# Recurrent gates, causal masks, head norms and rounds of a two-block model on one core

**Profile.** One profiled execution on the slowest core, in us unless ns is written; L12 is line 12 of the kernel. 1 busy time (PEld: TensorE's weight loads), 2 busy tenths in 40 slices (PEclk: granted clock), 3 DMA queues, 4 the chain that ended last, 5 costly groups with the idle time before them and its releaser, 6 DMA issues.

```text
span 3124.5 us, 43146 instructions
## 1 busy us (share of the span) xinstructions
PE 2783.2 (89%) x16738; PEld 2402.2 (77%) x16738; DVE 1641.1 (53%) x2311; ACT 1112.1 (36%) x1266; POOL 1117.4 (36%) x841
## 2 busy tenths in 40 slices
PE   7799998878999999999897699887786799999986
PEld 3687886656778878788796599887675699999985
DVE  1531327644531334213354552369884789888883
ACT  0321213221321223212233343443342377777752
POOL 0554542103454544445341378767455000000021
PEclk6899999988999999999998799988898799999997
DMA  9322223553222222222223344433233399999970
GB/s 366 113 105 94 94 82 126 193 198 121 81 94 86 103 89 76 94 95 104 82 95 125 135 151 173 162 122 121 95 109 129 133 361 354 360 354 362 357 283 18
DMA packets 69952, 499.63 MB, mean 160 GB/s; under 512 B 7664, under 2 KB 9072, under 8 KB 9520
## 3 DMA queue, kind: packets, MB, share of 16 engines
q1 hardware_dynamic: 67680, 492.86, 42.7%
q10 hardware_dynamic: 2128, 4.68, 0.4%
HBM read 496.47 MB, written 1.05 MB: 159 GB/s over the span
## 4 chain that ended last, share of the span: by engine, by line
PE 67%; DVE 10%; issue 9%; POOL 9%; ACT 2%; DMA 0%; DVEq 0%; POOLq 0%; ACTq 0%
PE bank L317 21%; PE bank L319 21%; PE bank L318 21%; POOL wlo L260 9%; DVE tmp L1797 1%; PE bank L408 1%; PE bank L1064 1%; PE bank L2251 0%; DVE small L1108 0%; PE bank L624 0%; PE bank L697 0%; DVE xm L1131 0%; ACT tmp L1759 0%; DVE xm L1130 0%; DVE h L658 0%
## 5 line engine op out<-in xcount | busy, mean ns | idle before, releaser
L260 POOL TENSOR_TENSOR wlo<-raw,whi 128x512 fp32r<-128x512 f32 x836 | 1116.9, 1368 | 1976.5 <-ACT whi L294 1889.3
L317 PE MATMUL bank<-xm,whi 128*128 128x512 f32 (+1 forms) x2432 | 845.6, 348 | 101.3 <-POOL wlo L260 38.4
L294 ACT CAST whi<-raw 128x2048 fp32r<-128x2048 f32 x206 | 392.8, 1908 | 1318.4 <-PE bank L319 1273.7
L318 PE MATMUL bank<-xm,whi 128*128 128x512 f32 (+1 forms) x2432 | 836.3, 344 | 0.0
L319 PE MATMUL bank<-xm,wlo 128*128 128x512 f32 (+1 forms) x2432 | 835.5, 344 | 0.0
L317 PEld LDWEIGHTS bank<-xm,whi 128*128 128x128 f32 x2432 | 475.7, 196 | 165.7 <-issue 50.7
L318 PEld LDWEIGHTS bank<-xm,whi 128*128 128x128 f32 x2432 | 476.5, 196 | 49.1 <-issue 0.2
L319 PEld LDWEIGHTS bank<-xm,wlo 128*128 128x128 f32 x2432 | 475.5, 196 | 50.0
L270 DVE TENSOR_TENSOR wlo<-raw,whi 128x2048 fp32r<-128x2048 f32 x141 | 323.2, 2292 | 40.4 <-ACT whi L310 40.4
L880 DVE TENSOR_TENSOR work<-work,bank 128x512 f32<-128x512 f32 (+1 forms) x88 | 54.6, 620 | 533.8 <-ACT work L865 533.8
L317 PE MATMUL bank<-whi,hid 128*128 128x256 f32 x1024 | 296.3, 289 | 7.5 <-DVE bank L2333 7.4
(11 more groups left out here) (354 smaller groups left out, 3618.5 us busy)
## 6 DMA issues: line engine op xcount, KB each, us to landing
raw<-stream SPq DMA_DIRECT2D x422, 1024.0 KB, 4.8
tmp<-stream SPq DMA_DIRECT2D x48, 1024.0 KB, 4.8
h<-x_t ACTq DMA_DIRECT2D x1, 2048.0 KB, 9.7
out<-work ACTq DMA_DIRECT2D x1, 1024.0 KB, 4.8
work<-constants ACTq DMA_DIRECT2D x1, 320.0 KB, 3.0
tmp<-constants ACTq DMA_DIRECT2D x1, 256.0 KB, 3.4
work<-constants ACTq DMA_DIRECT2D x1, 256.0 KB, 2.7
work<-p_t ACTq DMA_DIRECT2D x1, 256.0 KB, 2.7
```

Of the source, the lines that this page charges most:

```text
L260: last = nc.gpsimd.tensor_tensor(wlo[:, at, part], raw[:, slot, part], whi[:, at, part].bitcast(F32), ALU.subtract)
L294: nc.scalar.copy(whi[:, wslot(n, slot), :], raw[:, slot, :]).then_inc(hi_done, 1)
L317: pe.matmul(out, w_hi, x_hi, start=start, stop=False, skip_group_check=True)
L318: pe.matmul(out, w_hi, x_lo, start=False, stop=False, skip_group_check=True)
```

**Starting point.**

- median of three runs: 3123.24 us
- profiled execution: 3126.33 us
- its span: 3124.5 us
- mean granted TensorE clock: 0.929 of full speed
- TensorE busy (matmul): 2783.2 us, 89%
- VectorE busy: 1641.1 us, 53%
- ScalarE busy: 1112.1 us, 36%
- GpSimd busy: 1117.4 us, 36%
- DMA: 499.63 MB, mean 160 GB/s

**Computes.**

```python
h = rmsnorm(x, g_mix)
q, k, v, xr, gr, ga, gb = split(h @ w_in)
lam = exp(sum(lam_q1 * lam_k1)) - exp(sum(lam_q2 * lam_k2)) + lam_init

# differential attention, 8 heads, two score maps of 64 columns each, values of 128
s = where(kpos <= qpos, einsum(q, k) * scale, neg)
pr = softmax(s)
a = pr[:, :, 0] - lam * pr[:, :, 1]
o = rmsnorm(a @ v, g_subln, 1e-5) * (1 - lam_init)      # norm over a head's 128 columns
attn_branch = o @ w_attn_br

# recurrent unit
xc = causal_depthwise_conv(xr, w_conv, b_conv)
r, ig = sigmoid(xc @ w_rg + b_rg), sigmoid(xc @ w_ig + b_ig)
log_a = -8 * r * softplus(-lru_lambda)
a = exp(log_a)
u = sqrt(-expm1(2 * log_a)) * (ig * xc)
hr = scan(h_t = a_t * h_{t-1} + u_t)
lru_branch = (hr * gelu(gr)) @ w_lru_br

x = x + (sigmoid(ga) * attn_branch + sigmoid(gb) * lru_branch) @ w_out
```

**Modification.** In `qkv` the factor sqrt(1 - a^2) is made from tanh of half the exponent and (1 + a), so the reciprocal on VectorE and the wait of the square roots for it are gone; VectorE multiplies by (1 + a) behind the roots instead. In `diff_attention` TensorE adds the triangular mask to the scores with one more matmul a block, the masked block of keys is left out of scores, exponentials, differences, transposes and values, ScalarE reads scores from PSUM, and the order on TensorE is changed. Squares of the heads are summed by TensorE to two columns for 128 tokens, the roots and reciprocals are taken on 16 columns and spread by TensorE. In `mix` ScalarE rounds the high parts that VectorE rounded before, and the sigmoids of the branch gates stand there. The core of the diff:

```diff
# qkv
-    nc.scalar.activation(t8[:, kb, :], r8[:, kb, :], ACT.Tanh, scale=neg_sp[:, kb:kb + 1])
+    nc.scalar.activation(t8[:, kb, :], r8[:, kb, :], ACT.Tanh, scale=half_sp[:, kb:kb + 1])
...
-    act.wait_ge(lru_ratio.sem, kb + 1)
-    nc.scalar.activation(t8[:, kb, :], t8[:, kb, :], ACT.Sqrt).then_inc(lru_sqrt.sem, 1)
+    nc.scalar.activation(t8[:, kb, :], t8[:, kb, :], ACT.Sqrt, scale=-1.0).then_inc(lru_sqrt.sem, 1)
...
-    for kb in range(KD):
-        dve.wait_ge(lru_tanh.sem, KD + kb + 1)
-        run(nc.vector.tensor_scalar(ratio[:, :], t8[:, kb, :], -1.0, 1.0, ALU.mult, ALU.add))
-        run(nc.vector.reciprocal(ratio[:, :], ratio[:, :]))
-        nc.vector.scalar_tensor_tensor(out=t8[:, kb, :], in0=t8[:, kb, :], scalar=-2.0, in1=ratio[:, :],
-                                       op0=ALU.mult, op1=ALU.mult).then_inc(lru_ratio.sem, 1)
-        run(nc.vector.tensor_tensor(i8[:, kb, :], i8[:, kb, :], h[:, kb, spare], ALU.mult))
+    run(nc.vector.tensor_copy(mask_ident, ident), nc.vector.tensor_copy(mask_tri, cst("tri_f", 128)))
+    run(*[nc.vector.tensor_tensor(i8[:, kb, :], i8[:, kb, :], h[:, kb, spare], ALU.mult) for kb in range(KD)])
     for kb in range(KD):
         dve.wait_ge(lru_sqrt.sem, kb + 1)
+        run(nc.vector.scalar_tensor_tensor(out=t8[:, kb, :], in0=r8[:, kb, :], scalar=1.0, in1=t8[:, kb, :],
+                                           op0=ALU.add, op1=ALU.mult))
# diff_attention, TensorE
-    last = mm3(pe, ps(2 * (i % 2) + c)[:, q * 256:q * 256 + 256], dq[0][r, i, at], dq[1][r, i, at],
-               dk[0][r, i, :], dk[1][r, i, :], True)
+    out = ps(2 * (i % 2) + c)[:, q * 256:q * 256 + (q + 1) * P]
+    mm3(pe, out, dq[0][r, i, at], dq[1][r, i, at],
+        dk[0][r, i, 0:(q + 1) * P], dk[1][r, i, 0:(q + 1) * P], True)
+    last = pe.matmul(out[:, q * P:q * P + P], mask_ident, mask_tri, start=False, stop=True, ...)
...
     for i in range(8):
         if i < 7:
             scores(i + 1)
-        pe.wait_ge(s["df_prob"], i + 1)
...
         c_unit(pe, n, n % RING, [ps(7)[:, b * 256:b * 256 + 256] for b in range(2)], lat)
+        pe.wait_ge(s["df_prob"], i + 1)
...
+        for at, (b, q) in enumerate(blocks_kept):      # (0, 0), (0, 1), (1, 1)
+            last = pe.transpose(ps(4)[:, at * P:at * P + P], dsm(i)[:, q, 0, b * P:b * P + P], ident)
+        if i >= 1:
+            values(i - 1)
+        if i >= 2:
+            head_squares(pe, i - 2)
# diff_attention, VectorE
-    run(nc.vector.tensor_copy(tmp[:, 2 * (i % 2):2 * (i % 2) + 2, :], pair(i % 2)[:, :, :]))
-    for q in range(2):
-        for c in range(2):
-            own = m[:, q, c, q * P:q * P + P]
-            run(nc.vector.tensor_tensor(own, own, cst("tri_f", 128), ALU.add))
-    run(nc.vector.memset(m[:, 0, :, P:2 * P], MASKED))
-    run(nc.vector.tensor_reduce(small[:, 4:8].rearrange("p (q c) -> p q c", q=2), m, AX_X, ALU.max))
+    run(*[nc.vector.tensor_reduce(small[:, 4 + 2 * q:6 + 2 * q],
+                                  pair(i % 2)[:, :, q * 256:q * 256 + (q + 1) * P], AX_X, ALU.max) for q in range(2)])
# diff_attention, ScalarE
-        split_next(act, n, n % RING, (n + ADA_TILES) // RING)
         act.wait_ge(tile_used, n + 1)
         nc.scalar.copy(dst, ps(7).rearrange("p (a b) -> p a b", a=2)).then_inc(s["ab_done"], 1)
+        if i >= 2:
+            square_head(act, i - 2)
+        split_next(act, n, n % RING, (n + ADA_TILES) // RING)
-    for gates in (r8, i8):
-        nc.scalar.activation(gates, gates, ACT.Sigmoid)
-    for c in range(4):
-        act.wait_ge(s["df_out"], 2 * c + 2)
-        nc.scalar.activation(pairs(c), h[:, 2 * c:2 * c + 2, spare], ACT.Square).then_inc(s["df_sq"], 1)
# mix, ScalarE
-    plain_splits(act, t0, t1)
+    def high_part(i, src):
+        k = i % KD
+        nc.scalar.copy(xm[:, 0, k, spare if KD <= i < 2 * KD else lat], src).then_inc(xm_h.sem, 1)
+    act.wait_ge(tile_used, t0)
+    for k in range(2):
+        high_part(k, g8[:, k, :])
+    square_head(act, 6)
+    square_head(act, 7)
+    act.wait_ge(df["df_ms"].sem, KD)
+    for odd in range(2):
+        last = nc.scalar.activation(head_root[:, 8 * odd:8 * odd + 8], ps(2 * odd)[:, P:P + 16:2], ACT.Sqrt, ...)
+    last.then_inc(df["df_std"].sem, 1)
+    for k in range(2, KD):
+        high_part(k, g8[:, k, :])
+    for gates in (r8, i8):
+        nc.scalar.activation(gates, gates, ACT.Sigmoid).then_inc(df["ab_done"].sem, 1)
+    splits = [(n, n % RING, (n + ADA_TILES) // RING) for n in range(t0, t1)]
+    split_next(act, *splits[0])
+    for k in range(KD):
+        if k % 2 == 0:
+            act.wait_ge(xm_f.sem, b_sum + k + 2)
+        high_part(KD + k, h[:, k, spare])
+    for at in splits[1:7]:
+        split_next(act, *at)
+    for k in range(KD):
+        act.wait_ge(xm_f.sem, b_sum + KD + k + 1)
+        high_part(2 * KD + k, r8[:, k, :])
+        if k == 1:
+            split_next(act, *splits[7])
+    for at in splits[8:]:
+        split_next(act, *at)
```

More of the change, by code:

```diff
@@ L124, in program @@
         ones_one = sb("ones_one", [P, SEQ])
-        ratio = sb("ratio", [P, SEQ])
+        head_sq = sb("head_sq", [P, SEQ])
         eps = sb("eps", [P, 3])
@@ L480, in linked, with run @@
         def linked(eng, link):
-            def run(ins):
-                ins.then_inc(link.sem, 1)
-                link.n += 1
+            def run(*several):
+                for ins in several:
+                    ins.then_inc(link.sem, 1)
+                link.n += len(several)
                 eng.wait_ge(link.sem, link.n)
@@ L1528, in program @@
         dv = [flat_hid[a][:, 2 * KD * SEQ:3 * KD * SEQ].rearrange("p (t c) -> p t c", t=2) for a in range(2)]
-        neg_sp, neg_lam, sub_gain = small[:, 48:56], small[:, 40:41], small[:, 41:42]
+        neg_sp, half_sp, neg_lam, sub_gain = small[:, 48:56], small[:, 24:32], small[:, 40:41], small[:, 41:42]
         lru_conv, gelu_sq, gelu_in, gelu_act, gelu_out, gates_done, xc_split = (
@@ L1603, in vector @@
                 run(nc.vector.tensor_scalar(neg_sp, neg_sp, -LRU_C, None, ALU.mult))
+                run(nc.vector.tensor_scalar(half_sp, neg_sp, 0.5, None, ALU.mult))
                 run(nc.vector.tensor_scalar(sub_gain, v("g_subln"), 1.0 - LAM_INIT, None, ALU.mult))
@@ L1628, in lru_in @@
             return Stage(tensor, vector, scalar)
-        qkv_evac, lru_tanh, lru_ratio, lru_sqrt, lru_prod = (sig(n) for n in ("qkv_evac", "lru_tanh", "lru_ratio", "lru_sqrt",
-                                                                            "lru_prod"))
+        qkv_evac, lru_tanh, lru_sqrt = (sig(n) for n in ("qkv_evac", "lru_tanh", "lru_sqrt"))
+        mask_ident, mask_tri = xm[:, 0, 3, SEQ:SEQ + P], xm[:, 0, 3, SEQ + P:TOK]
         def qkv():
@@ L1653, in scalar @@
                 for kb in range(KD):
-                    nc.scalar.activation(t8[:, kb, :], r8[:, kb, :], ACT.Tanh, scale=neg_sp[:, kb:kb + 1])\
+                    nc.scalar.activation(t8[:, kb, :], r8[:, kb, :], ACT.Tanh, scale=half_sp[:, kb:kb + 1])\
                         .then_inc(lru_tanh.sem, 1)
@@ L1700, in program, with head_squares, square_head @@
         df = {n: sig(n) for n in ("df_scores", "df_max", "df_exp", "df_prob", "df_turned", "df_split", "df_pv", "df_sq",
-                                  "df_ms", "df_std", "df_out", "ab_done")}
+                                  "df_ms", "df_std", "df_inv", "df_wide", "df_out", "ab_done")}
+        head_root, head_inv = small[:, 24:40], small[:, 0:16]
+        blocks_kept = [(0, 0), (0, 1), (1, 1)]
+        def head_squares(pe, i):
+            pe.wait_ge(df["df_sq"].sem, i + 1)
+            for t in range(2):
+                at = P + 2 * (i // 2 * 2 + t)
+                last = pe.matmul(ps(2 * (i % 2))[:, at:at + 2], head_sq[:, t * P:t * P + P], ones_one[:, 0:2], start=True, stop=True)
+            last.then_inc(df["df_ms"].sem, 1)
+        def square_head(act, i):
+            act.wait_ge(df["df_out"].sem, i + 1)
+            if i >= 1:
+                act.wait_ge(df["df_ms"].sem, i)
+            nc.scalar.activation(head_sq[:, :], h[:, i, spare], ACT.Square).then_inc(df["df_sq"].sem, 1)
         def diff_attention():
@@ L1707, in diff_attention @@
             s = {n: x.sem for n, x in df.items()}
-            pt = [xm[:, a, 0:2, spare] for a in range(2)]
+            pt = [xm[:, a, 0:3, SEQ:SEQ + P] for a in range(2)]
             def tensor(pe):
@@ L1712, in scores @@
                     if i >= 2:
-                        pe.wait_ge(s["df_max"], i - 1)
+                        pe.wait_ge(s["df_exp"], 4 * (i - 1))
                     for q in range(2):
@@ L1717, in scores, with values @@
                             r = slice(c * 64, c * 64 + 64)
-                            last = mm3(pe, ps(2 * (i % 2) + c)[:, q * 256:q * 256 + 256], dq[0][r, i, at], dq[1][r, i, at],
-                                       dk[0][r, i, :], dk[1][r, i, :], True)
-                    last.then_inc(s["df_scores"], 1)
```

(153 more changed lines are left out.)

**Outcome.** New time over old: 0.9954, so close to no change.

The changed kernel takes 3106.32 us (median of 7 runs, 3102.15 to 3115.88), the kernel before 3121.93 us in its 7 runs (3113.85 to 3127.72). The ratio is 0.9954, with a 95% interval of 0.9935 to 0.9973: faster by 15.6 us, where 51 us were forecast. The profiled execution took 3110.24 us and has a span of 3108.4 us.

What follows compares the result with a forecast made beforehand. TensorE was taken to wait in turn for split tiles held up behind VectorE, for VectorE in the attention, and at the end and mix. Gains of 15 + 26 + 8 + 2 = 51 us of 3123 gave 3072 us, range 3056 to 3095.

Steps and rivals of the forecast that it cites:

- 73.5 were forecast: Attention, to the last product of the gate tiles: 99.5 us before, with a forecast gain of 26 us.
- Ahead of the query, key and value tiles 15 us: Before these tiles: TensorE's 17.7 us idle shrinks as VectorE's reciprocal rounds go and square roots start at once; 15 us gained.
- VectorE ends close behind: Ahead of the attention: VectorE keeps scan, products and evacuations, some 57 us of work, so the gain is taken as 15 us.
- TensorE becomes the bound in the attention: Attention: VectorE, busy 72 of 80.7 us before, falls to about 5 us a head, leaving TensorE as the bound.
- About 9 us a head: Attention on TensorE: 48 projection products, sixteen for scores and mask, three transposes, six for values; 11.8 before, eight heads give 22 us.
- The products of a tile were put at 0.12 us each: Attention on TensorE: 48 projection products at 0.12 us, counted within about 9 us a head.
- About 4 us off the first head: First head of the attention: putting the projection ahead of the transposes saves about 4 us.
- At the end about 8 us: End of the attention: most of the 7.3 us wait for squares and the fp32 sums over 512 columns go; about 8 us.
- In the mix 2 us, with a wait of 5 us for the fourth tile: Mix: the 6.6 us wait goes, but ScalarE's added work makes TensorE wait about 5 us for the fourth tile; 2 us gained.
- The feared way to end slower: ScalarE's queue delays some 28 conversions by over 2 us, GpSimd can't catch up; 60 us back, 3132 us; slower: 0.02.

**Why the prediction was wrong in its size.**

The main cause of the shortfall: the four mask matmuls of a head, which read all 128 rows, stand singly behind each three score matmuls, which read 64. That stops the score matmuls of the two maps from running in pairs in the two halves of the array and makes TensorE go from 64 to 128 rows and back four times a head. The block of scores takes 2.97 us at full clock where it took 0.91, and the attention takes 97.8 us where it took 99.5 and 73.5 were forecast. With the mask matmuls left out the attention took 71.7 us and the kernel 3087.4 us, against 3106.3 for the change and 3121.9 before. With the same matmuls in another order, all masks behind the scores, the block took 1.39 us, the attention 83.5 and the kernel 3092.9 us. The gain that was measured comes mostly from the gates: with their part alone the kernel took 3114.6 us, 9.5 under the 3124.1 of the kernel before that ran beside it, and the attention began 13.9 us earlier.

Point by point:

- "Ahead of the query, key and value tiles 15 us": right. TensorE's 17.7 us of waiting for a split tile are gone, and the first scores come 13.8 us earlier. As the prediction said, VectorE ends close behind: TensorE has done its tiles 19.1 us earlier, then waits 6.7 us for the last evacuation.
- "TensorE becomes the bound in the attention": right; it is busy 80.1 of 80.7 us there and waits 0.5 us. "About 9 us a head": the step that failed. Seven heads took 81.6 us from tile to tile, 11.7 us each, where they took 80.3 before (11.5 each, and not the 11.8 that the prediction set out from). At full clock a head is 5.81 us for the tile, 2.97 for scores and mask, 0.25 for transposes, 0.91 for values and 0.54 for the squares, which is 10.5 us. Scores and mask were counted as sixteen matmuls without a price of their own; at the 0.12 us that the prediction gives for a product they are 1.9 us. The sums of the squares are not in its count at all. With the masks left out a head took 9.0 us; with all masks behind the scores it took 10.1 us, and the attention's 83.5 us are still 10 more than forecast: there TensorE waits 6.0 us for ScalarE's squares, and the clock is 0.87. The trace of the kernel before already held the pairs. In its timeline the twelve score matmuls are six starts of two; these are the first three:

```profile
2260.29 0.40 PE L317 MATMUL bank<-hid 64*128 64x256 f32 x2
2260.51 0.29 PE L318 MATMUL bank<-hid 64*128 64x256 f32 x2
2260.64 0.29 PE L319 MATMUL bank<-hid 64*128 64x256 f32 x2
```

- The products of a tile were put at 0.12 us each, their spacing where the granted clock is 1.00, that is 2.4 GHz. The clock was 0.80 of that through the attention of the changed kernel, against 0.85 before; with a clock of 0.50, 1.2 GHz, for most of it a tile took up to 8.4 us instead of 6.0. The eight tiles add up to 58.9 us, against 53.9 before. With the mask matmuls out, the clock is 0.94 and the tiles add up to 50.6 us. Of the 26 us that the mask costs in the attention, the eight blocks of scores are 21.4 us (29.7 against 8.3) and the tiles 8.3; against that go 3.6 us more of waiting for squares in the run without masks. How much of it goes through the clock was not run by itself.
- "About 4 us off the first head": 3.0 us came. The projection starts ahead of the transposes, 10.2 us behind the first score where it was 13.2. More was there to be had: behind 6.7 us of idle time the clock stands at half, and at that clock the scores of the first two heads with their masks take all of the 10.2 us. Without masks, at the same clock, they took 2.9 us.
- "At the end about 8 us": 4.5 us came. The 7.3 us wait for the squares and the sums over 512 columns are gone, but 1.3 us of waiting for the last values and 2.4 us ahead of the first tile of the mix are new.
- "In the mix 2 us, with a wait of 5 us for the fourth tile": the mechanism did not appear; TensorE waits for GpSimd nowhere in the mix. The mix is 3.4 us longer for other reasons: 3.5 us for 32 matmuls that spread the roots of the norm, 2.1 us between the squares of the last head and the second tile, and a first tile at half clock (8.2 against 6.0 us); against that the wait of 6.6 us for low parts is 2.4 us now. The feared way to end slower, conversions so late that 60 us are lost, did not come either: from 2100 to 2372 us TensorE waits 1.6 us for GpSimd's tiles.

The Trainium skill bears on the failed step. The page "TensorE: Matmul & The Clock Gate", Part 3, says that small matmuls placed in different tiles of the array run at the same time; the pairs in these traces agree, with 0.89 us for twelve matmuls in two halves and 1.58 us in one. The page "TensorEngine Tiling (Array Packing)", section Key Properties, says: "Changing tiling mode (not just tile) drains the TensorE". The runs agree in direction: with the same matmuls the block takes 1.39 us with the masks together, 1.69 with them in two places and 2.97 in four, where the pairs are lost too. Of the 2.08 us that the masks add to a block, lost pairs alone cost 0.69 and the four masks in one place 0.50; the other 0.89 go to parting the masks, of which only the first 0.30 were measured by themselves. That the array drains there no run shows.

**What to carry to other kernels.**

In this case a matmul added to a run of smaller ones was priced by its neighbours. So look in the timeline whether such a run starts in pairs, and put full-height matmuls behind it, not into it. Here the same sixteen matmuls took 1.39 or 2.97 us a head by order alone. And where work moves from a busy engine to one that is to become the bound, add up a whole round of that engine from measured starts. Here a head was put at 9 us and took 11.7, and the attention gave 24 us less than forecast, of the 35 that were missed in all.

**What the runs showed of the hardware.**

TensorE can be busy without a gap and still be granted less clock: through the attention of the changed kernel it was busy 97.2 of 97.9 us at a clock of 0.80, and without the mask matmuls 67.6 of 71.8 us at 0.94.

VectorE's steps on 256 columns stretched where GpSimd worked all the time (49.20 of 49.20 us). Of the groups by shape, 2100 to 2190 us in the changed kernel, the first ran alongside GpSimd's splitting, the second from 2104.3 to 2107.1 us, while GpSimd stood idle (2101.7 to 2113.7):

```profile
L1686 DVE SCALAR_TENSOR_TENSOR tmp<-work,tmp 128x256 f32<-128x256 f32 x8 | 10.3, 1292 | 8.4 <-ACT tmp L1665 8.4
L1683 DVE TENSOR_TENSOR work<-work,h 128x256 f32<-128x256 f32 x8 | 2.8, 419 | 0.0
```

The same size took 1292 ns and 419 ns. That the two are different operations is not the reason: in the kernel before, the one step of the first kind (L1685) that ran alongside GpSimd took 1125 ns, the seven others 424 to 426 ns. At 419 ns the eight steps would take 7.0 us less, an estimate from these two rows, and VectorE's tail keeps TensorE waiting for 6.7 us; that was not run. The Trainium skill, page "SBUF — State Buffer", section "SBUF: two separate sides", says that VectorE steps with two SBUF inputs and GpSimd share a pair of ports that one of them holds for a whole instruction; these rows agree. The ports themselves no run here shows.
